# The normed input's tiles 1088 bytes apart instead of 1536, and moved by 32 bytes

**Trace summary.** One profiled execution on the slowest core, in us unless ns is written; L12 is line 12 of the kernel. 1 busy time (PEld: TensorE's weight loads), 2 busy tenths in 40 slices (PEclk: granted clock), 3 DMA queues, 4 the chain that ended last, 5 costly groups with the idle time before them and its releaser, 6 DMA issues.

```text
span 2885.2 us, 62065 instructions
## 1 busy us (share of the span) xinstructions
PE 2765.3 (96%) x24636; PEld 2682.3 (93%) x24636; DVE 2289.4 (79%) x3726; ACT 1499.6 (52%) x2555; POOL 447.3 (16%) x487
## 2 busy tenths in 40 slices
PE   5999989999999998999999999999999999999998
PEld 5999878999999998789999998899987999999998
DVE  7999766679978786666898998788877789777654
ACT  3445655564454475555545447543776644544642
POOL 0016012010110210200004011202046101102102
PEclk9999999999999999999999999999999999999999
DMA  9996403459968752235797894488421589676353
GB/s 340 354 363 211 150 14 119 143 185 333 358 222 289 243 179 85 67 114 187 277 337 253 313 341 155 156 328 327 166 95 60 184 306 346 220 273 217 132 189 132
DMA packets 173162, 632.28 MB, mean 219 GB/s; under 512 B 19216, under 2 KB 19600, under 8 KB 172560
## 3 DMA queue, kind: packets, MB, share of 16 engines
q1 hardware_dynamic: 124128, 450.82, 44.0%
q10 hardware_dynamic: 48816, 178.41, 17.4%
HBM read 628.10 MB, written 1.05 MB: 218 GB/s over the span
## 4 chain that ended last, share of the span: by engine, by line
PE 81%; DVE 11%; ACT 5%; issue 1%; DMA 1%; POOL 0%; ACTq 0%; DVEq 0%; SPq 0%; POOLq 0%
PE psum L608 23%; PE psum L610 23%; PE psum L609 23%; DVE w_lo L578 4%; DVE qkv L1449 1%; DVE ada_w L651 1%; ACT w_hi L566 1%; DVE xl L2731 1%; PE psum L2829 1%; PE psum L1830 1%; DMA raw<-stream_dram 1%; PE psum L2849 1%; PE psum L2843 1%; PE psum L624 1%; ACT sm L2326 1%
## 5 line engine op out<-in xcount | busy, mean ns | idle before, releaser
L608 PE MATMUL psum<-h_hi,w_hi 128*128 128x256 f32 (+1 forms) x4464 | 1259.6, 282 | 4.5 <-DVE w_lo L578 1.7
L609 PE MATMUL psum<-h_hi,w_lo 128*128 128x256 f32 (+1 forms) x4464 | 1250.8, 280 | 0.0
L610 PE MATMUL psum<-h_lo,w_hi 128*128 128x256 f32 (+1 forms) x4464 | 1248.5, 280 | 0.0
L578 DVE TENSOR_TENSOR w_lo<-raw,w_hi 128x1024 fp32r<-128x1024 f32 x852 | 1071.4, 1261 | 150.4 <-ACT w_hi L566 149.2
L566 ACT ACTIVATE w_hi<-raw 128x1024 fp32r<-128x1024 f32 x852 | 875.9, 1055 | 361.9 <-DMA raw<-stream_dram 173.0
L608 PEld LDWEIGHTS psum<-h_hi,w_hi 128*128 128x128 f32 x4464 | 842.1, 189 | 13.5 <-DVE h_lo L1205 5.5
L609 PEld LDWEIGHTS psum<-h_hi,w_lo 128*128 128x128 f32 x4464 | 842.0, 189 | 0.8 <-issue 0.7
L610 PEld LDWEIGHTS psum<-h_lo,w_hi 128*128 128x128 f32 x4464 | 842.0, 189 | 0.0
L608 PE MATMUL psum<-u_hi,w_hi 128*128 128x256 f32 x1584 | 440.3, 278 | 1.1 <-ACT length L1162 1.1
L610 PE MATMUL psum<-u_lo,w_hi 128*128 128x256 f32 x1584 | 440.4, 278 | 0.0
L609 PE MATMUL psum<-u_hi,w_lo 128*128 128x256 f32 x1584 | 440.1, 278 | 0.0
(11 more groups left out here) (456 smaller groups left out, 3511.8 us busy)
## 6 DMA issues: line engine op xcount, KB each, us to landing
raw<-stream_dram SPq DMA_DIRECT2D x852, 512.0 KB, 4.2
ada_w<-ada_dram ACTq DMA_DIRECT2D x328, 512.0 KB, 5.3
tmp<-c_dram ACTq DMA_DIRECT2D x8, 512.0 KB, 4.1
x<-x_dram SPq DMA_DIRECT2D x1, 1024.0 KB, 10.8
ctx_x<-ctx_dram ACTq DMA_DIRECT2D x1, 1024.0 KB, 4.8
means<-means_dram ACTq DMA_DIRECT2D x1, 1024.0 KB, 5.3
out_dram<-tmp SPq DMA_DIRECT2D x4, 256.0 KB, 2.4
const<-const_dram SPq DMA_DIRECT2D x1, 785.0 KB, 13.4
```

Of the source, the lines that this page charges most:

```text
L578: p.nc.vector.tensor_tensor(p.w_lo[:, slot].rearrange("p k m -> p (k m)"), p.raw[:, slot], p.w_hi[:, slot].rearrange("p k m -> p (k m)").b ...
L608: mm(out, p.w_hi[:, slot, k], hi, start=start, stop=False, skip_group_check=skip)
L609: mm(out, p.w_lo[:, slot, k], hi, start=False, stop=False, skip_group_check=skip)
L610: return mm(out, p.w_hi[:, slot, k], lo, start=False, stop=stop, skip_group_check=skip)
```

**Starting point.**

| | before |
|---|---|
| device time, median of 3 | 2892.85 us (2891.65 to 2902.41) |
| time of the profiled execution, and its span | 2887.03 us, 2885.2 us |
| mean granted TensorE clock | 0.986 of full speed |
| TensorE busy | 2765.3 us (96%), 24636 multiplications |
| VectorE busy | 2289.4 us (79%) |
| ScalarE busy | 1499.6 us (52%) |
| GpSimd busy | 447.3 us (16%) |
| chain that ended last | PE 81%, DVE 11%, ACT 5% |
| moved by DMA | 632.28 MB, mean 219 GB/s |

**Task.**

```python
h = modulate(x, norm_ffn1[l], sh1, sc1)      # rms_norm(x, gain) * (1 + scale) + shift
x = x + 0.5 * (1.0 + g1)[:, None] * swiglu(h, ffn1_w1[l], ffn1_w3[l], ffn1_w2[l])
h = modulate(x, norm_mix[l], sh2, sc2)
...
qkv, z, b_raw, a_raw, q_lat, kv_lat, k_pe, gate_a, gate_b = jnp.split(h @ w_in, offsets, axis=-1)
...
def swiglu(h, w1, w3, w2):
    return (jax.nn.silu(h @ w1) * (h @ w3)) @ w2
```

**Modification.**

`ROW`, the room of one tile of `h_hi` and `h_lo`, goes from 384 to 272 columns, 1536 to 1088 bytes. The one-column buffer `table` is allocated in front of `h_hi` instead of behind `root`. By that, the tiles of `h_hi` and `h_lo` begin at 0 modulo 64 bytes; 1088 and 1536 are both multiples of 64. The buffers that lie between the old and the new place of `table` (`length`, `tmp`, `rinv`, `var`, `mean`, `root`) also begin elsewhere modulo 64, and everything behind `h_lo` moves down by 7168 bytes, a multiple of 64 too. The instructions and their order stay.

```diff
-ROW = 384
+ROW = 272
...
         self.x = sb("x", [P, KD, T])
+        self.table = sb("table", [P, 1])
         self.fold_hi = sb("h_hi", [P, KD, ROW], F32R)
         self.fold_lo = sb("h_lo", [P, KD, ROW], F32R)
...
         self.root = sb("root", [P, 2])
-        self.table = sb("table", [P, 1])
         self.const = sb("const", [P, N_CONST])
```

**Forecast.** TensorE was taken to bound the kernel where the change acts. 13,392 multiplications x 3.4 ns gave 45 us, cut to some 41 us for stretches set by transfers or VectorE: 2893 - 41 = 2852 us, range 2842 to 2882.

**Effect.** Change in run time: +0.73%.

The change made the kernel slower: 2913.95 us (median of 5 runs, 2911.57 to 2915.1) against 2892.85 us, a ratio of 1.0073 with a 95% interval of 1.0055 to 1.009. I had forecast 2852 us.

The account below looks back on a forecast made before the run.

Parts of the forecast that it names:

- The number of multiplications: Multiplications with the normed input: 4464 on each of three lines, 13,392 in all.
- the way of costing them: Normed-input multiplications: 13,392 x 3.4 ns = 45 us, nearly all on the chain that ends last.
- The strongest way to the other side: Up stage: normed tiles at 1088-byte spacing collide more often, 13,392 steps lose 1.5 ns each, 2913 us; slower had chance 0.05.
- The failed term: Normed-input multiplications: aligning tiles to a multiple of 64 closes the 3.4 ns gap between up and down stage, 45 us.

**Why the prediction was wrong.**

**The main cause.** The kernel lost 0.73% (2892.85 to 2913.95 us) because with the normed tiles 1088 bytes apart TensorE starts its three-pass multiplications 118.3 ns apart where it had done so 116.7 or 117.8 ns apart; on top of that the down stages, whose operands kept their places modulo 256, fell into their fast pace of 113.3 ns in one block only of nine, in place of four. The spacing is what costs: with 1088 bytes alone, the tiles' start left as it was, the ratio was 1.0076 (1.006 to 1.0093); with 1280 bytes, a multiple of 256, it was 1.0004 (0.9984 to 1.0024); with 1152 bytes, a multiple of 128 only, it was 1.0061 (1.0039 to 1.0084). This fits the rule that tiles should lie at one place modulo 256 (at 1088 bytes they lie at four, at 1152 at two), but a threshold of closeness between 1280 and 1152 bytes would sort these runs as well, so the rule is argued and not shown.

**Where the time lies in the two profiles.** The span grew by 2911.0 - 2885.2 = 25.8 us. The mean distance between starts went from 117.17 to 118.29 ns for some 13,200 multiplications with the normed input (15 us), from 115.87 to 117.41 ns for some 4,750 with the gated one (7 us), and from 115.1 to 117.7 ns for some 1,820 with other operands in the same code (5 us). That is 27 us, the growth of the span and a little more. The profiled execution before was one of the quicker ones, so the medians are 21 us apart.

**What was right.** TensorE's pace bounds the stages, transfers and VectorE leave room, and no wait arose: the idle time before the first line of the three was 4.5 us before and 4.3 us after. The number of multiplications and the way of costing them (13,392 times a difference in pace) were right too. The strongest way to the other side that I had named, a spacing under which reads collide more often, 1.5 ns each, 2913 us, gave the time within 1 us. That is luck in the number: its size was an assumption, the multiplications with the normed input lost 1.1 ns and some 15 us, and the rest came from down stages and other products, which it left out. What collides with what has not been shown.

**The step that failed.** I compared one up stage (116.7 ns) with one down stage (113.3 ns), put the 3.4 ns between them down to the normed tiles' start at 32 modulo 64, and multiplied by 13,392 to 45 us. Two facts refute it. First, the down stage has no pace of its own: in the same trace the second feed-forward block's down stage, with the same code and the same buffer at 0 modulo 64, made 426 multiplications in 50 us and had 117.8 ns from start to start. I had taken one stretch for a property of an address. Second, with the tiles moved to 0 modulo 64 and their spacing left at 1536 bytes, all nine up stages of the profile ran at 117.8 ns and the ratio was 1.0037 (1.0024 to 1.005), slower, not faster. (The scratch buffers behind them moved by 32 bytes with them.) There the normed and the gated tiles begin at the same place even modulo 256. The failed term is thus the gain of 3.4 ns per multiplication from the start; in the changed kernel it was a loss of 1.1 ns, from 117.17 to 118.29.

**What stands in its place.** In the profiles TensorE settles, for a given placement, into one of a few steady rhythms and mostly keeps it until the operand changes or something interrupts the stream. These are the paces of the long stretches. For tiles that all begin 32 past a multiple of 64, at one place modulo 256, it is 116.7 or 117.8 ns; for tiles at 0 modulo 64, at one place modulo 256, 113.3 or 117.8 ns; with 1152 bytes 117.8 ns; with 1088 bytes 118.3 or 118.9 ns, by the start. A shorter rhythm exists beside them: in the kernel before, the third block's up stage began at 120.0 ns for some sixty multiplications and then went to 116.7 ns without a pause. Which rhythm it takes is not fixed by program and addresses: two profiles of the unchanged kernel had the same stretch of the fifth block's down stage (from 1707.8 us) at 113.3 ns and at 117.8 ns.

**Why the down stages suffered.** They follow the up stages without a pause. In the eight profiles (the unchanged kernel twice, the changed one, five other layouts) there are 72 passages from an up to a down stage. After an up stage that ended at 117.8 ns or slower, the down stage began at 117.8 ns in 51 of 51; after one at 116.7 ns it began at 113.3 ns in 12 of 21. Those 12 all lie in the three profiles of the unchanged kernel and of the one with 1280 bytes; in these same three, the down stage began at 117.8 ns in 6 of 6 after an up stage at 117.8 ns. The one fast down stage in the profile after, the fifth block's, also began at 117.8 ns. It kept that pace across four short multiplications at 1705.2 us, and ran at 113.3 ns only after TensorE had waited for ScalarE:

```profile
1713.28 0.28 PE L610 MATMUL psum<-u_lo,w_hi 128*128 128x256 f32 x1
1715.06 0.39 PE L608 MATMUL psum<-u_hi,w_hi 128*128 128x256 f32 x1 [1.51 <-ACT length L1162]
```

In the kernel before, the same stage changed from 117.8 to 113.3 ns at such a wait (1.35 us between starts), but in its second profile it kept 117.8 ns across one of 1.62 us. A pause can free a stage from the slow pace and does not always do so. The changed layout with 7168 unused bytes, which put the gated tiles back at their exact old addresses, stayed slow, 1.0066 (1.0048 to 1.0083). So the gated tiles' own new address is not the cause, and the counts speak for a slow pace that is carried over. They do not prove it: a third thing that slows both stages would give them too, and no run put a pause between the stages.

**The measured distances beside two written figures.** The Trainium skill, TensorE: Matmul & The Clock Gate, section Back-to-back issue gap, says that in a stream of weight loads and multiplications the spacing is set by both together, and gives N/2.4 + 2.5 ns for a multiplication by itself, an estimate of 109.2 ns for 256 columns. The long stretches here show 113.3 to 118.9 ns, all above that estimate, which fits the first half; no run changed the weight loads, so none shows it. The Trainium skill, SBUF — State Buffer, section Specifications (TRN2), gives 16-byte cachelines. All placements tried here differ by multiples of 32 bytes, whole lines by that, and yet the ratio is 1.0061 at 1152 bytes and 1.0004 at 1280, so the line size alone does not account for what was measured.

**What stays open.** Why the spacing matters was not found. Whether places modulo 256 or a threshold of closeness is the rule rests on four spacings; 1408 bytes, wider than 1280 but 128 beyond a multiple of 256, would tell the two apart and was not tried. What picks the rhythm at the start of a stage is open.

**What to carry to other kernels.**

A pace read from one stage of a trace is a sample, not a property of the operand: read the same code in every stage where it runs, and in a second profile, before a difference of 3% is put down to an address. Where TensorE is the bound, measure before packing moving tiles closer, and try first a spacing that keeps their place modulo 256 (here 1280 bytes in place of 1536 saved 4096 bytes per partition at no measured cost, 1.0004 with an interval of 0.9984 to 1.0024, and 1088 cost 0.7%). When a stage slows whose operands were not touched, look also at the stage that runs into it.

**What the runs showed of the hardware that I had not expected.**

- Back-to-back multiplications of 128 x 256 at the full 2.4 GHz do not have one pace. Stretches of several hundred run at 113.3, 116.7, 117.8, 118.3 or 118.9 ns (the longest, 1535 steps at 117.8 ns, with only the start moved), constant over tens of microseconds while VectorE, ScalarE and transfers come and go.
- The choice between paces differs from one execution of the same program to the next. The unchanged kernel took 2881.64 to 2904.63 us in 18 runs on one chip, and the one with only the start moved 2896.77 to 2913.69 us in 10.
- In the eight profiles, in 51 of 51 passages, a down stage that followed an up stage of 117.8 ns or more began at 117.8 ns, though its own buffer allowed 113.3 ns elsewhere. In the kernel before, four short multiplications ended a pace of 113.3 ns (at 1690.2 us, 117.8 after them), and a wait of 1.35 us between starts ended one of 117.8 (at 1699.5 us, 113.3 after it).
